# Gather before the wide expert: 4 x 96 one-hot columns per matmul in place of 4 x 128

## The diff under test

The wide gather's matmuls read 96 columns for each of the four experts (the first 64 slots and 32 more) and write 384 contiguous columns of the bank. The copies read the bank with a stride of 96 in place of 128. The wide expert is the first of its quad, so its further 32 slots stay at columns 64 to 95. `ALL` is 96, `CAP` is 64.

```diff
@@ gather_wide (TensorE)
-                            ins = pe.matmul(bank[1 + t % 3][:], (x_hi, x_lo)[k][:, a, t * P:(t + 1) * P],
-                                            place_r[:, a].rearrange("p e k s -> p (e k s)"),
+                            ins = pe.matmul(bank[1 + t % 3][:, 0:4 * ALL].rearrange("p (e s) -> p e s", e=4),
+                                            (x_hi, x_lo)[k][:, a, t * P:(t + 1) * P],
+                                            place_r[:, a].rearrange("p e k s -> p e (k s)")[:, :, 0:ALL],
                                             start=k == 0 and a == 0, stop=k == 1 and a == TT - 1)
@@ tokens_out (ScalarE; VectorE has the same edit)
                     act.copy(xg[:, t, :].rearrange("p (e s) -> p e s", e=4),
-                             bank[1 + t % 3][:].rearrange("p (e k s) -> p e k s", e=4, k=2)[:, :, 0, :])
+                             bank[1 + t % 3][:, 0:4 * ALL].rearrange("p (e s) -> p e s", e=4)[:, :, 0:CAP])
                     act.copy(xg_x[:, t, :], bank[1 + t % 3][:, CAP:ALL]).then_inc(xg_out_a, 1)
```

## The program it belongs to

```python
def grouped_moe(x, router_w, router_b, w_gate, w_up, w_down):
    t = x.reshape(B * S, D)                 # 256 tokens, D = 2048
    ...
    combine = jnp.einsum('tk,tke->te', gate, jax.nn.one_hot(idx, N_EXPERTS, dtype=jnp.float32))
    for e in range(N_EXPERTS):              # 16 experts, hidden width 512
        h = jax.nn.silu(t @ w_gate[e]) * (t @ w_up[e])
        y = y + combine[:, e:e + 1] * (h @ w_down[e])
```

## Where the time went without the edit

| | |
|---|---|
| median of three runs | 1685.16 us |
| the profiled execution's own time | 1681.74 us |
| its span in the trace | 1680.0 us |
| TensorE (PE) busy | 1569.1 us, 93% of the span |
| share of PE in the chain that ended last | 74% |
| share of DMA in that chain | 16% |
| matmul lines 1060 and 1047 in that chain | 1% and 3% |

### Its profile

How to read it: one execution, slowest core, us unless ns; L and a number is a source line. 1 busy time by engine, 2 the same in 40 slices (tenths; PEclk the granted TensorE clock), 3 DMA queues, 4 the chain that set the end, 5 groups by cost and what they waited for, 6 DMA issues and landing times.

```text
span 1680.0 us, 19190 instructions
## 1 busy us (share of the span) xinstructions
PE 1569.1 (93%) x7905; PEld 921.0 (55%) x7905; DVE 673.5 (40%) x949; ACT 432.7 (26%) x549; POOL 33.2 (2%) x29
## 2 busy tenths in 40 slices
PE   7999999998999999899859999999799999999994
PEld 6888786885344343343228878788434335334331
DVE  5445325636123232323175474463533233123226
ACT  5334335424210111011034453342511101011102
POOL 0010000000000000000022000000000000000000
PEclk9999999998999999999979999999899999999997
DMA  9574322647999999999996465344899998999995
GB/s 354 197 256 179 126 101 83 243 165 282 410 428 428 426 428 430 427 428 428 428 377 226 176 237 188 130 171 172 344 426 427 427 427 380 407 403 428 427 428 208
DMA packets 48740, 531.48 MB, mean 316 GB/s; under 512 B 5409, under 2 KB 5985, under 8 KB 10642
## 3 DMA queue, kind: packets, MB, share of 16 engines
q1 hardware_dynamic: 45234, 518.08, 75.7%
q0 software_dynamic: 3424, 12.25, 2.0%
HBM read 528.20 MB, written 2.10 MB: 316 GB/s over the span
## 4 chain that ended last, share of the span: by engine, by line
PE 74%; DMA 16%; DVE 5%; ACT 2%; issue 1%; POOL 0%; SPq 0%; DVEq 0%; ACTq 0%
PE bank L1080 28%; DMA w_all<-in_moe_w_down 14%; PE bank L725 10%; PE bank L727 10%; PE bank L726 10%; PE bank L1047 3%; PE bank L1135 3%; PE bank L859 2%; DMA w_all<-in_moe_w_gate_up 1%; PE bank L1112 1%; DVE X L2216 1%; PE bank L1060 1%; PE bank L932 1%; PE bank L1175 1%; DVE X L1776 1%
## 5 line engine op out<-in xcount | busy, mean ns | idle before, releaser
L1080 PE MATMUL bank<-w_all,xg 128*64 128x512 f32 x2016 | 452.9, 598 | 20.3 <-DMA w_all<-in_moe_w_gate_up 18.5
L725 PE MATMUL bank<-w_hi,T_hi 128*128 128x512 f32 x768 | 302.6, 394 | 3.6 <-DVE w_lo L1731 2.4
L1080 PEld LDWEIGHTS bank<-w_all,xg 128*64 128x64 f32 x2016 | 139.0, 137 | 297.5 <-issue 258.9
L727 PE MATMUL bank<-w_hi,T_lo 128*128 128x512 f32 x768 | 299.5, 390 | 0.0
L726 PE MATMUL bank<-w_lo,T_hi 128*128 128x512 f32 x768 | 299.5, 390 | 0.0
L1731 DVE TENSOR_TENSOR w_lo<-w_land,w_hi 128x2048 fp32r<-128x2048 f32 (+1 forms) x96 | 214.3, 2240 | 201.0 <-ACT w_hi L1363 201.0
L1363 ACT CAST w_hi<-w_land 128x2048 fp32r<-128x2048 f32 (+1 forms) x100 | 184.4, 1853 | 246.3 <-PE bank L727 241.1
L2205 DVE TENSOR_TENSOR y_lo<-bank,y_hi 128x512 fp32r<-128x512 f32 x62 | 42.9, 691 | 504.5 <-ACT y_hi L1579 504.5
L2216 DVE SCALAR_TENSOR_TENSOR X<-bank,weight,X 128x512 f32<-128x512 f32 x256 | 174.0, 743 | 49.3 <-PE bank L1135 49.2
L725 PEld LDWEIGHTS bank<-w_hi,T_hi 128*128 128x128 f32 x768 | 144.6, 188 | 36.6 <-issue 5.6
L727 PEld LDWEIGHTS bank<-w_hi,T_lo 128*128 128x128 f32 x768 | 144.5, 188 | 30.4
(11 more groups left out here) (295 smaller groups left out, 1089.1 us busy)
## 6 DMA issues: line engine op xcount, KB each, us to landing
w_all<-in_moe_w_gate_up SPq DMA_DIRECT2D x126, 2048.0 KB, 16.7
w_all<-in_moe_w_down SPq DMA_DIRECT2D x64, 2048.0 KB, 21.5
w_land<-in_ev_w_in SPq DMA_DIRECT2D x32, 1024.0 KB, 5.1
w_land<-in_od_w_in SPq DMA_DIRECT2D x32, 1024.0 KB, 4.9
w_land<-in_ev_w_out SPq DMA_DIRECT2D x16, 1024.0 KB, 4.8
w_land<-in_od_w_out SPq DMA_DIRECT2D x16, 1024.0 KB, 4.8
w_land<-in_att_w SPq DMA_DIRECT2D x7, 1024.0 KB, 4.7
early<-in_moe_w_gate_up SPq DMA_DIRECT2D x2, 2048.0 KB, 17.7
```

What stands on the lines that cost most here:

```text
L725: pe.matmul(dst, hi_l, hi_r, start=start, stop=False)
L727: return pe.matmul(dst, lo_l, hi_r, start=False, stop=stop)
L1080: ins = pe.matmul(dst[halves[h], :], cols(c), U.weights(q, pos + h)[:, c, :], start=start and c == 0, stop=stop and c == 3)
```

## A guess before measuring

The prediction took TensorE to set the pace in the wide gather, with the weight stream pausing behind it until TensorE frees buffers: 1685.16 - 3.45 = 1681.7 us, range 1680.6 to 1683.2.

## Timing with the edit

Change in run time: -0.21%.

The changed kernel took 1681.84 us (median of 22 runs, 1679.55 to 1688.6), the kernel before 1685.13 us on the same occasions. The ratio is 0.9979 with a 95% interval of 0.9969 to 0.9989, that is 3.5 us less (1.9 to 5.2), and 3.3 us by the medians. The forecast was 1681.7 us. One run of the kernel before took 9048.57 us, and the ratio goes by the fast runs alone.

A forecast was written before the change was run, and what follows sets the result against it.

The forecast's parts named there:

- the forecast term: Wide gather: cutting 128 of 512 columns from each of 64 matmuls gives back 14.77 - 11.32 = 3.45 us.
- TensorE sets the pace in the wide gather: Wide gather: one unbroken chain piece, 14.77 us for 64 matmuls of 512 columns; copies of the banks do not hold it.
- The price of 384 columns lies halfway between 256 and 512, 11.32 us: Wide gather: halfway between the ordinary gather's 7.87 us (256 columns, separated runs) and 14.77 us (512 columns).
- The pause shrinks and does not vanish: Weight stream, 1422.5 to 1427.5 us at 79 GB/s: TensorE's release comes 3.45 us earlier, shortening the pause equally.
- The whole saving reaches the end: Behind the pause the saturated stream starts and ends earlier, so all 3.45 us arrive: 1685.16 to 1681.7 us, 0.205%.
- The rival, that the saturated stream ends at its old time: Later weight stream: TensorE merely waits 3.45 us longer for weights, leaving 1685.2 us; chance of within 0.2%: 0.45.

## Review

### Why the prediction was right, but for the size of one term

The main cause: the wide gather, whose 64 matmuls put the tokens into their slots, took 11.73 us instead of 14.77, and this saving of 3.04 us went on to the end, because the stream of expert weights had run dry behind the gather and restarted only when TensorE freed buffers. The kernel became 3.5 us faster (1.9 to 5.2), 3.3 by the medians; 3.45 had been forecast. That the median of 1681.84 us lies so close to the forecast of 1681.7 is partly luck: the forecast term was 0.41 us too large, and the interval of the gain is 3.3 us wide. That interval does not decide whether the gain is over 0.2%.

- *TensorE sets the pace in the wide gather.* Right. The restart of the weights followed 24.94 us after the start of the gather instead of 27.99. With 256 columns per matmul the gather lost 6.4 us and the kernel 6.2 us (3.9 to 8.6); with 32 matmuls of 256 columns more in it the gather grew by 4.05 us and the kernel by 4.7 us (2.0 to 7.4).
- *The price of 384 columns lies halfway between 256 and 512, 11.32 us.* This step missed by 0.41 us: the gather took 11.73 us, so the term was 3.04 us and not 3.45. Read side by side, the 384 columns took 11.39 us, so 0.34 us is the price of four separated runs of 96. That the 256-column gather also reads separated runs did not make the halfway price hold. The Trainium skill, "TensorE: Matmul & The Clock Gate", section "Back-to-back issue gap", gives N/2.4 + 2.5 ns as the gap of an isolated matmul of N columns at full clock; by it the estimate would be 53.3 ns less a matmul, 3.4 us in all. The trace does not quite agree: 231 - 183 = 48 ns.
- *The pause shrinks and does not vanish.* Right: the five microseconds ahead of the restart moved 328 GB/s where they had moved 79.
- *The whole saving reaches the end.* Right as far as the traces follow it. From the start of the gather to the weight transfers issued ahead of the last gather, near 1530 us, passed 128.60 us, against 131.64 in two executions with the old wide gather and the same fall of the granted clock: 3.04 us less.
- *The rival, that the saturated stream ends at its old time.* It did not happen here, but the traces show it elsewhere. With 3.23 us cut from an ordinary gather at 1287 us, in the saturated stream, TensorE's waits for weights rose from 4.5 to 7.0 us, and the wide gather started 116.88 us after the transfers issued ahead of the cut, where kernels that leave this gather alone had 116.82 to 118.17. The kernel gained 1.9 us (0.3 to 3.5), so its timing leaves open how much of the 3.23 us reached the end. With the same cut at 1534 us TensorE's waits behind it rose from 2.0 to 5.1 us, and the kernel gained 0.8 us (2.9 less to 1.0 more). The chain that ended last ran through all three gathers, so being on it did not tell them apart. The pause did.
- *What the prediction left open.* The saturated stream did not forgive a delay. With 32 further matmuls in the gather at 1287 us the next weights were issued 3.84 us later, and the kernel became 3.4 us slower (1.7 to 5.1), though TensorE had 4.5 us of waits behind it. From 1300 to 1325 us the stream moved 405 GB/s instead of 427, a loss of 1.3 us; the wide gather started 2.87 us later, and what made up the rest stays open.

The two profiled spans, 1680.0 and 1679.8 us, would have suggested no gain. The gather of the changed kernel starts 1.76 us later, and a fall of the granted clock cost it 1.66 us in the wide expert; the same fall appears in a kernel that does the work of the kernel before up to there.

### What to carry to other kernels

In this kernel TensorE and the weight stream run nearly balanced. There the chain that ended last names one of them at each instant and does not tell what a saving is worth. In a kernel like this, look behind the place of the saving for the next pause of the other resource: here the saving in front of a pause arrived, and in the traces those in front of a full stream turned into waits. An added delay need not be forgiven at the same place, so a test that adds time does not stand for one that takes it away.

### What the runs showed of the hardware

- The same 2.59 us of idle TensorE was followed in six profiled executions by a stretch of 4 us at a mean granted clock of 0.56 to 0.72, so partly at the lower of the two levels (1.2 and 2.4 GHz), and by no such fall in two; in one of these it came about 15 us later. The 24 matmuls behind it took 8.96 us in both without the fall, and with it 10.62 or 10.63 us in five and 12.22 us in one.
- A moving operand of four separated runs of 96 columns took 0.34 us more over 64 matmuls than 384 columns side by side (11.73 against 11.39 us, one execution each).
- A DMA share of 0.98 to 1.02 went with 374 to 378 GB/s as well as with 428 to 433: the share did not show that the stream was losing bytes.
